# RG-LRU of a two-layer hybrid backbone: gate products in pairs of PSUM banks

## The diff under test

PSUM columns 2048 to 4095 (banks 4 to 7) become two pairs of banks. A turn now takes a pair: two gate products of one gate (column blocks 0 and 1, or 2 and 3), or both gates of column block 4, or two products g, or one product g alone, or the fifth product xb of the next block, which had bank 4 to itself. A full pair of one gate, or of g, is taken out by one activation of 1024 columns; column block 4 by two of 512. A turn waits until what was there two turns earlier has been taken out; where that was xb's last product, until VectorE's taps have read it. That product is made after all gates of the block and ahead of g; the conv activation, the taps and the cast do the 512 columns of the two short sequences ahead of the 2048.

```diff
--- before.py
+++ after.py
@@ -498,9 +498,19 @@
 
         return grid(banks[4 + hh])[:, 4 * (a % 2):4 * (a % 2) + 4, 16 * j:16 * j + 16]
 
-    def rg_turn(c, d, b, gt):
-
-        return 25 * c + (10 * d + 2 * b + gt if gt is not None else 20 + b)
+    def rg_pair(n):
+
+        return psum[:, 2048 + 1024 * (n % 2):2048 + 1024 * (n % 2 + 1)]
+
+    def rg_turn(kind, c, i=0):
+
+        if kind == "X":
+            return 14 * c - 3 if c else 0
+        return 14 * c + i + (1 if kind == "G" else 12 if c < 7 else 11)
+
+    def rg_short(c):
+
+        return rg_pair(rg_turn("X", c))[:, 0:512]
 
     def rg_s(L, c, d):
 
@@ -819,42 +829,50 @@
         def rg(p, L):
             turns = []
 
-            def turn(done):
+            def turn(sem, key):
 
                 n = len(turns)
-                if n >= 3:
-                    q.wait_ge(*sg["rg_taken"].at(turns[n - 3]))
-                turns.append(done)
-                return banks[5 + n % 3]
+                if n >= 2:
+                    q.wait_ge(*sg[turns[n - 2][0]].at(turns[n - 2][1]))
+                turns.append((sem, key))
+                return rg_pair(n)
 
             def xb(c, b):
                 if b == 0:
                     wait_w(q, ("rg", c))
-                if c >= 1:
-                    q.wait_ge(*sg["rg_xc"].at((c - 1, b // 4)))
-                mm8(banks[b], wslot["rg", c], 256 * (c // 2 % 2), 128, lambda k: hT_all[:, k, RG_BLOCKS[b]], sg["rg_xmm"].up((c, b)))
-
-            def gates(c, d, b):
-                q.wait_ge(*sg["rg_xcb"].at((c, b // 4)))
-                for gt in range(2):
-                    bk = turn((c, d, b, gt))
-                    pe.matmul(bk, lhsT=L.gw[c % 2][:, 2 * d + gt, :], rhs=L.xcb[:, RG_BLOCKS[b]], start=True, stop=True).then_inc(*sg["rg_gtmm"].up((c, d, b, gt)))
-
-            def g(c, b):
-                bk = turn((c, 0, b, None))
-                mm8(bk, wslot["rg", c], 256 * (c // 2 % 2) + 128, 128, lambda k: hT_all[:, k, RG_BLOCKS[b]], sg["rg_gmm"].up((c, b)))
-
-            for b in range(5):
+                if c >= 1 and b < 4:
+                    q.wait_ge(*sg["rg_xc"].at((c - 1, 0)))
+                bk = banks[b] if b < 4 else turn("rg_xc", (c, 1))[:, 0:512]
+                mm8(bk, wslot["rg", c], 256 * (c // 2 % 2), 128, lambda k: hT_all[:, k, RG_BLOCKS[b]], sg["rg_xmm"].up((c, b)))
+
+            def gates(c, d, i):
+
+                q.wait_ge(*sg["rg_xcb"].at((c, i // 4)))
+                bk = turn("rg_taken", (c, d, i, i // 4))
+                for h in range(2):
+                    gt, b = (i % 2, 2 * (i // 2) + h) if i < 4 else (h, 4)
+                    pe.matmul(bk[:, 512 * h:512 * (h + 1)], lhsT=L.gw[c % 2][:, 2 * d + gt, :], rhs=L.xcb[:, RG_BLOCKS[b]], start=True, stop=True).then_inc(*sg["rg_gtmm"].up((c, d, i, h)))
+
+            def g(c, i):
+                bk = turn("rg_taken", (c, 0, i, None))
+                for h in range(2 if i < 2 else 1):
+                    mm8(bk[:, 512 * h:512 * (h + 1)], wslot["rg", c], 256 * (c // 2 % 2) + 128, 128, lambda k: hT_all[:, k, RG_BLOCKS[2 * i + h]], sg["rg_gmm"].up((c, i, h)))
+
+            for b in (4, 0, 1, 2, 3):
+                if b == 4:
+                    wait_w(q, ("rg", 0))
                 xb(0, b)
             for c in range(8):
                 q.wait_ge(*sg[f"gw{c % 2}"].at(c))
                 for d in range(2):
-                    for b in range(5):
-                        gates(c, d, b)
-                        if c + 1 < 8 and (5 * d + b) % 2 == 1:
-                            xb(c + 1, (5 * d + b) // 2)
-                for b in range(5):
-                    g(c, b)
+                    for i in range(5):
+                        gates(c, d, i)
+                        if c + 1 < 8 and 5 * d + i in (1, 3, 5, 7):
+                            xb(c + 1, (5 * d + i) // 2)
+                if c + 1 < 8:
+                    xb(c + 1, 4)
+                for i in range(3):
+                    g(c, i)
 
         stages = dict(pre=pre, hgrn=hgrn, attn=attn, out=out, rg=rg)
         q.wait_ge(*sg["cbf"].at(0))
@@ -1090,13 +1108,13 @@
             def tap(c):
 
                 xc = L.xc[c % 2]
-                for s_, cols in ((0, slice(0, 2048)), (1, slice(2048, 2560))):
+                for s_, cols in ((1, slice(2048, 2560)), (0, slice(0, 2048))):
                     for b in (range(4) if s_ == 0 else (4,)):
                         q.wait_ge(*sg["rg_xmm"].at((c, b)))
                     if c >= 2:
                         q.wait_ge(*sg["rg_v"].at((c - 2, 1)))
                         q.wait_ge(*sg["rg_xcb"].at((c - 2, s_)))
-                    act.activation(out=xc[:, cols], in_=psum[:, cols], func=AF.Identity, scale=cw[:, 2, c:c + 1],
+                    act.activation(out=xc[:, cols], in_=psum[:, cols] if s_ == 0 else rg_short(c), func=AF.Identity, scale=cw[:, 2, c:c + 1],
                                    bias=vt[:, V_CB + c:V_CB + c + 1]).then_inc(*sg["rg_tap"].up((c, s_)))
 
             def tanh(c, d):
@@ -1108,17 +1126,22 @@
                     q.wait_ge(*sg["rg_mul"].at((c - 1, d)))
                 if c >= 2 and d == 0:
                     q.wait_ge(*sg["rg_y"].at(c - 2))
-                for b in range(5):
-                    for gt, dst in ((0, a), (1, u)):
-                        q.wait_ge(*sg["rg_gtmm"].at((c, d, b, gt)))
-                        act.activation(out=dst[:, RG_BLOCKS[b]], in_=banks[5 + rg_turn(c, d, b, gt) % 3], func=AF.Tanh, scale=0.5,
-                                       bias=gbh[:, d, gt, c:c + 1]).then_inc(*sg["rg_taken"].up((c, d, b, gt)))
-
-            def silu(c, b):
-                if b == 0 and c >= 1:
+                for i in range(4):
+                    gt, h = i % 2, i // 2
+                    q.wait_ge(*sg["rg_gtmm"].at((c, d, i, 1)))
+                    act.activation(out=(a, u)[gt][:, 1024 * h:1024 * (h + 1)], in_=rg_pair(rg_turn("G", c, 5 * d + i)), func=AF.Tanh, scale=0.5,
+                                   bias=gbh[:, d, gt, c:c + 1]).then_inc(*sg["rg_taken"].up((c, d, i, 0)))
+                for gt in range(2):
+                    q.wait_ge(*sg["rg_gtmm"].at((c, d, 4, gt)))
+                    act.activation(out=(a, u)[gt][:, 2048:2560], in_=rg_pair(rg_turn("G", c, 5 * d + 4))[:, 512 * gt:512 * (gt + 1)], func=AF.Tanh, scale=0.5,
+                                   bias=gbh[:, d, gt, c:c + 1]).then_inc(*sg["rg_taken"].up((c, d, 4, gt)))
+
+            def silu(c, i):
+                if i == 0 and c >= 1:
                     q.wait_ge(*sg["rg_y"].at(c - 1))
-                q.wait_ge(*sg["rg_gmm"].at((c, b)))
-                act.activation(out=L.gs[:, RG_BLOCKS[b]], in_=banks[5 + rg_turn(c, 0, b, None) % 3], func=AF.Silu).then_inc(*sg["rg_taken"].up((c, 0, b, None)))
+                n = 1024 if i < 2 else 512
+                q.wait_ge(*sg["rg_gmm"].at((c, i, n // 512 - 1)))
+                act.activation(out=L.gs[:, 1024 * i:1024 * i + n], in_=rg_pair(rg_turn("S", c, i))[:, 0:n], func=AF.Silu).then_inc(*sg["rg_taken"].up((c, 0, i, None)))
 
             def decay(c):
                 for d in range(2):
@@ -1138,15 +1161,15 @@
             tap(0)
             for c in range(8):
                 if c >= 1:
-                    for b in range(5):
-                        silu(c - 1, b)
+                    for i in range(3):
+                        silu(c - 1, i)
                 tanh(c, 0)
                 tanh(c, 1)
                 if c + 1 < 8:
                     tap(c + 1)
                 decay(c)
-            for b in range(5):
-                silu(7, b)
+            for i in range(3):
+                silu(7, i)
 
         stages = dict(pre=pre, hgrn=hgrn, attn=attn, out=out, rg=rg)
         q.wait_ge(*sg["vt"].at(0))
@@ -1509,8 +1532,8 @@
         def rg(p, L):
             def taps(c):
                 xc = L.xc[c % 2]
-                for s_, (t0, T, n) in enumerate(((0, 2048, 1), (2048, 256, 2))):
-                    xb = psum[:, t0:t0 + n * T].rearrange("p (s t) -> p s t", s=n)
+                for s_, t0, T, n, xb in ((1, 2048, 256, 2, rg_short(c)), (0, 0, 2048, 1, psum[:, 0:2048])):
+                    xb = xb.rearrange("p (s t) -> p s t", s=n)
                     xo = xc[:, t0:t0 + n * T].rearrange("p (s t) -> p s t", s=n)
                     q.wait_ge(*sg["rg_tap"].at((c, s_)))
                     for j, (o0, o1, i0, i1) in ((0, (2, T, 0, T - 2)), (1, (1, T, 0, T - 1)), (3, (0, T - 1, 1, T))):
@@ -1525,7 +1548,7 @@
 
                 u = L.u[c % 2][d]
                 q.wait_ge(*sg["rg_taken"].at((c, d, 4, 1)))
-                q.wait_ge(*sg["rg_xc"].at((c, 1)))
+                q.wait_ge(*sg["rg_xc"].at((c, 0)))
                 stt(u, u, 1.0, L.xc[c % 2], ALU.add, ALU.mult).then_inc(*sg["rg_v"].up((c, d)))
 
             def scans(c, d):
@@ -1553,7 +1576,7 @@
 
             def y(c):
                 q.wait_ge(*sg["rg_sum"].at(c))
-                q.wait_ge(*sg["rg_taken"].at((c, 0, 4, None)))
```

(5 more changed lines are left out.)

## The program it belongs to

```python
def odd_mixer(h, w_in, w_out, conv_w, conv_b, gate_w, gate_b, lam, s0):
    xb, g = jnp.split(h @ w_in, 2, axis=-1)
    xc = centred_dwconv(xb, conv_w, conv_b)            # width 4, per channel
    xblk = xc.reshape(B, T, H_C, BW_C)                 # 8 blocks of 128
    for d in range(2):                                 # forward, backward
        gates = jnp.einsum('bthi,ghij->gbthj', xblk, gate_w[d])
        gates = gates.reshape(2, B, T, W_C) + gate_b[d][:, None, None, :]
        r, i = jax.nn.sigmoid(gates[0]), jax.nn.sigmoid(gates[1])
        log_a = -RG_C * r * jax.nn.softplus(-lam[d])
        a = jnp.exp(log_a)
        u = jnp.sqrt(-jnp.expm1(2.0 * log_a)) * (i * xc)
        hs, h_fin = linear_recurrence(a, u, s0[:, d])
        ...
    y = (outs[0] + outs[1]) * jax.nn.silu(g)
    return y @ w_out, jnp.stack(finals, axis=1)
```

## The kernel as it stood

| | |
|---|---|
| median of three runs | 1429.06 us |
| the profiled execution: its time, span of its slowest core | 1430.18 us, 1428.6 us |
| spans of the eight cores | 1413.4 to 1428.6 us |
| mean granted TensorE clock, cores | 0.849 to 0.861 |
| busy over the span: PE, DVE, ACT, POOL | 939.7, 929.0, 894.6, 112.1 us |
| RG-LRU stretch, 1150 to 1200 us: PE, DVE, ACT busy | 30.74, 44.62, 40.28 of 50 us, clock 0.83 |
| the stretch 1000 to 1050 us: PE, DVE, ACT busy | 25.54, 40.40, 41.36 of 50 us, clock 0.77 |
| conv activations of successive blocks start at (128x512 one) | 992.66, 1035.03, 1077.43, 1120.81, 1162.98, 1206.25, 1250.06 us |

### One profiled run, no edit

How to read it: one execution, slowest core, us unless ns; L and a number is a source line. 1 busy time by engine, 2 the same in 40 slices (tenths; PEclk the granted TensorE clock), 3 DMA queues, 4 the chain that set the end, 5 groups by cost and what they waited for, 6 DMA issues and landing times.

```text
span 1428.6 us, 20589 instructions; the slowest of 8 cores (1413.4 to 1428.6 us)
## 1 busy us (share of the span) xinstructions
PE 939.7 (66%) x6375; PEld 447.9 (31%) x6481; DVE 929.0 (65%) x1468; ACT 894.6 (63%) x1387; POOL 112.1 (8%) x111
## 2 busy tenths in 40 slices
PE   0414697767868666878787859976655556643695
PEld 0212343433334332444343424432212222211242
DVE  3234476888878852546464556745798888897685
ACT  2435686978879672565656543436788887786132
POOL 0100000000000004000000100001122210110000
PEclk9955899989889788999998989998787888786698
DMA  9998003030300306314030548741111101001677
GB/s 283 282 279 284 34 5 38 2 41 1 34 9 5 34 9 103 24 11 69 6 66 1 148 104 248 210 154 15 19 19 18 19 1 19 4 0 73 207 235 236
DMA packets 103849, 119.67 MB, mean 84 GB/s; under 512 B 68896, under 2 KB 75200, under 8 KB 102592
## 3 DMA queue, kind: packets, MB, share of 16 engines
q1 hardware_dynamic: 41264, 97.38, 21.4%
q0 software_dynamic: 62480, 20.98, 13.6%
HBM read 109.42 MB, written 26.23 MB: 95 GB/s over the span
## 4 chain that ended last, share of the span: by engine, by line
PE 30%; ACT 19%; DVE 18%; issue 16%; DMA 12%; SPq 1%; POOLq 1%; DVEq 1%; ACTq 1%; POOL 0%
PE psum L545 10%; DMA phase<-w_mod 7%; DVE phase L1169 7%; DVE phase L1177 6%; PE psum L721 5%; PE psum L811 5%; PE psum L603 3%; ACT phase L1114 2%; DVE phase L1180 2%; ACT phase L982 2%; DMA y_all<-phase 2%; PE psum L841 2%; ACT phase L1136 2%; ACT phase L1127 1%; ACT phase L1060 1%
## 5 line engine op out<-in xcount | busy, mean ns | idle before, releaser
L545 PE MATMUL psum<-persist 128*128 128x512 bf16 x1237 | 324.6, 414 | 143.3 <-ACT phase L1121 121.8
L1169 DVE TENSOR_TENSOR phase<-psum,phase 128x512 f32<-128x512 f32 (+3 forms) x228 | 156.0, 704 | 154.0 <-ACT phase L1062 63.4
L545 PEld LDWEIGHTS psum<-persist 128*128 128x128 bf16 x1280 | 130.7, 105 | 312.6 <-issue 200.2
L721 PE MATMUL psum<-persist 128*128 128x512 bf16 x611 | 153.1, 398 | 33.3 <-POOLq L1699 10.7
L811 PE MATMUL psum<-phase,persist 128*128 128x512 bf16 x624 | 150.2, 392 | 27.8 <-DVE phase L1169 27.0
L871 ACT ACTIVATE phase<-phase 128x1024 bf16<-128x1024 f32 x60 | 63.3, 1054 | 136.7 <-DVE phase L1169 124.9
L1177 DVE SCALAR_TENSOR_TENSOR phase<-phase,psum 128x128 f32<-128x128 f32 x304 | 105.1, 346 | 37.9 <-PE psum L639 7.1
L1169 DVE TENSOR_TENSOR phase<-phase 128x1024 bf16<-128x1024 f32 (+5 forms) x76 | 109.4, 1448 | 29.8 <-ACT phase L1136 21.9
L1177 DVE SCALAR_TENSOR_TENSOR phase<-phase 128x512 bf16<-128x512 f32 (+3 forms) x84 | 97.3, 1182 | 40.0 <-ACT phase L1114 35.3
L1177 DVE SCALAR_TENSOR_TENSOR phase<-psum,persist,phase 128x256 bf16<-128x256 f32 (+2 forms) x128 | 106.7, 877 | 22.7 <-ACT phase L1099 13.0
L1114 ACT ACTIVATE phase<-psum,persist 128x512 f32<-128x512 f32 x160 | 96.5, 698 | 25.3 <-PE psum L841 25.3
(11 more groups left out here) (133 smaller groups left out, 1440.5 us busy)
## 6 DMA issues: line engine op xcount, KB each, us to landing
phase<-w_mod SPq DMA_DIRECT2D x24, 1024.0 KB, 17.4
phase<-xall SPq DMA_DIRECT2D x20, 1024.0 KB, 11.0
xres<-phase SPq DMA_DIRECT2D x10, 1024.0 KB, 8.7
phase<-xres SPq DMA_DIRECT2D x10, 1024.0 KB, 6.6
y_all<-phase SPq DMA_DIRECT2D x10, 1024.0 KB, 8.0
persist<-w_in_e POOLq DMA_DIRECT2D x32, 256.0 KB, 10.3
phase<-pm SPq DMA_DIRECT2D x4, 1280.0 KB, 8.0
persist<-w_in_o POOLq DMA_DIRECT2D x16, 256.0 KB, 5.1
```

The source lines that it names most:

```text
L545: ins = pe.matmul(out, lhsT=w[:, k, c0:c0 + n], rhs=rhs_of(k), start=k == 0, stop=k == 7)
L721: ins = pe.matmul(bk, lhsT=w[:, k, c0:c0 + 128], rhs=hT_all[:, k, t0:t0 + 512], start=k == 0, stop=k == 7)
L1169: return dve.tensor_tensor(out=out, in0=in0, in1=in1, op=op)
```

## On the chip

Faster: a run takes 1.4% less time than it did.

The changed kernel takes 1410.45 us, the median of four runs (1409.38 to 1413.22), against 1428.99 us for the kernel before; the ratio is 0.9863, 95% interval 0.9823 to 0.9902. The forecast was 1412.

A forecast was written before the change was run, and what follows sets the result against it. ScalarE was taken to bound the RG-LRU, with TensorE where ScalarE waits for it; 2.3 us for each of six blocks, 14, plus about 3.5 in the first and last, near 17.5 us less, gave 1412 us, range 1403 to 1426.

The forecast's parts named there:

- What bounds the stage: RG-LRU: ScalarE sets the order, one channel block every 42 to 44 us, and TensorE where ScalarE waits for it.
- The SiLU part: SiLU of a block: eight late matmuls remain in place of sixteen, 6.35 us becomes about 5.0, 1.3 less.
- The tanh part: Tanh rounds of a block: 3.25 us becomes about 2.63, less about 1.0 new idle before conv; net 0.9 less.
- The sum: Whole RG-LRU: 2.3 us for each of six blocks, 14, and about 3.5 in first and last; near 17.5 us.
- The activations' width: ScalarE's tanh round: 1024-column activations should take 1.09 us each, 2.18 a round; TensorE's 2.63 us is longer.
- The other side: RG-LRU blocks: tightly coupled turns, 0.4 us more a round, conv's wait 2 us; block 0.3 us longer, 1431 us; no own chance.
- VectorE fits: RG-LRU blocks: VectorE's 38 us of work a block fit into the new 40.5 us or so.

## Afterwards

### Why the prediction was right

The main cause: a fourth bank in the turns of the gates and of g lets TensorE run four products ahead and not three. With four single banks, 512-column activations and the changed order, the kernel took 1399.48 us; with the wait set to three products and nothing else changed, 1437.81 us, 38 us more: ScalarE's waits for gate products and for late products g grew from 7.2 and 18.8 us to 24.8 and 36.1. The changed kernel gets most of this by its two pairs, 1410.45 us. Against the kernel before (1428.99 us) the gain is smaller, 18.5 us. The two pairs give up some 11 us against four single banks, and the change also puts conv's 512 columns of the short sequences first: put alone into the kernel before, that order made the RG-LRU blocks, from the first conv activation to the last square root, 8.4 us longer (349.39 us in place of 340.96).

- **What bounds the stage** was read rightly: ScalarE in order, and TensorE where ScalarE waits for it. Before, ScalarE waited 35.6 us for late products of g (the projection that SiLU takes) and 25.3 us for gate products in the RG-LRU phase; after, 22.8 and 17.6 us, and some 7.5 us new ahead of the conv activation, for the fifth conv product.
- **The SiLU part** was to go from 6.35 to about 5.0 us, 1.3 less. It takes 5.44 us in each of the seven blocks after the first, and before it took 6.35 to 7.99 us, 7.31 in the mean of the six that precede the last: 1.87 us less. Two sizes were off in opposite directions and partly cancel, which is luck. The block that was read was the shortest of all. And the eight late matmuls take 3.57 us, not 3.1: their starts lie 0.43 us apart, the lower of the clock's two levels (1.2 GHz), after 13.5 us in which TensorE had nothing to do; at 2.4 GHz eight take 1.89 us. With TensorE kept busy by 32 unused matmuls the granted clock rose from 0.82 to 0.95, the eight took 1.89 us and the kernel 1401.44 us. The Trainium skill, "TensorE: Matmul & The Clock Gate", in the section "Wait — 56ns, not 53.3ns?", gives 426.7 and 215.7 ns from start to start for 512 columns, cold and warm; this trace agrees, with 0.43 us and, from the 32 unused matmuls and the eight, (7.07 - 1.89)/24 = 0.216 us.
- **The tanh part** was to gain 0.9 us: rounds of 2.63 us that TensorE sets in place of 3.25, less a new wait of 1.0 us ahead of the conv activation. TensorE's rounds are 2.59 us and the new wait is 1.08 us. From the end of the SiLU to the conv activation it was 15.20 us in every block and is 14.12 to 14.86, 14.59 in the mean: 0.61 us less. The first round after the SiLU is where the rest stayed: in the block shown its first four gate products run at the lower clock (2.06 us, where four take 1.03 in the later rounds), and over the six blocks ScalarE waited 0.67 to 1.36 us ahead of the second round, against 0.53 ahead of a later one.
- **The sum.** Six blocks at 2.48 us (from 42.90 to 40.42 us in the mean) are 14.9, the first block gave 2.76 and the last 1.94: 19.6 us in that stretch, 18.5 by the medians; 17.5 were forecast. The forecast carried 2.3 us a block, though its two parts, 1.3 and 0.9, make 2.2; and its 3.5 us for the first and the last block came without a working, where 4.7 were measured. The first block has no SiLU; its gain is that of its tanh rounds, 17.52 to 12.57 us of tanh, less conv's wait of 0.97 and a start 1.1 us later.
- **The activations' width** was put into ScalarE's round (2.18 us in place of 2.42), with TensorE's as the longer one. That holds: with the pairs kept and every one taken out by two activations of 512 columns the kernel took 1408.88 and 1414.09 us, as the changed one. The change does take 8.3 us off ScalarE's busy time (894.6 to 886.3 us); with the narrow activations ScalarE is busy for that time and waits that much less, and only in the last block, where TensorE has no conv products to make, is the tanh 1.2 us longer.
- **The other side,** two deep turns that couple the engines so that conv's wait is 2 us and each round loses a signal, did not come about, but its root is real: the pairs cost some 11 us against four single banks (1410.45 and 1399.48 us). A pair is given back only when 1024 columns are out, so the SiLU part is 0.43 us longer in a block, and conv's wait 0.57 us (1.08 in place of 0.51), since its product waits for a whole pair.
- **VectorE fits**, as forecast: between blocks its wait for the square root grew from 1.86 us to 2.19 to 2.94. With four single banks it has hardly any slack left, with 48.53 us busy of 50.

Shown by runs: the number of products ahead, the late matmuls (sixteen again with the activations unchanged: 1419.84 us), the low clock's price and the small part of the width. The order of conv, put alone into the kernel before, gave 1441.64 us in one run, with the blocks of every core 8 to 9 us longer; its size rests on that run and its trace. Whether the pairs could keep conv's old order was not tried.

### What to carry to other kernels

Where one engine fills PSUM banks and another empties them, count how many products can be ready when the emptying engine comes back from other work; each missing one is made late, and here, after 13.5 us in which TensorE was idle, at the low clock (eight matmuls in 3.57 us in place of 1.89). Wider activations shorten an engine's busy time, but paid here only where that engine, and not the one that fills, set the round: about 1 us, in the last block. With the same banks, small turns in a ring gave more here (1399.48 us) than large turns in pairs (1410.45 us), since a bank comes back sooner.

### What the runs showed of the hardware

- Of activations of 512 columns from PSUM, one behind another, each further one took 0.57 us where it was a tanh with a per-partition bias (four in 2.42 us, a single one 0.71), and 0.49 us where it was a SiLU without one (four in 2.07 us, a single one 0.60). The Trainium skill, "ScalarE: Activation LUTs", under "What ACT_TABLE_LOAD costs", gives 280 ns + 0.833 ns a column with one bias pointer, about 93 ns less without, and an overlap of 93 ns back to back; worked out for 512 columns that is an estimate of 0.61 and 0.52 us from one to the next, 6 to 8% above the trace.
- TensorE's level does not follow from the idle time ahead alone: in the kernel with the extra matmuls, the sixteen matmuls of the first two g products took 6.42 us in one block, after 3.69 us without work, and 4.89 us in another, after 5.94 us; in the changed kernel they took 3.61 us, after 1.49 us without work.
- GpSimd's cast of 2048 columns took 1.90 us in the old order and takes 4.35 us in the new one, where it falls beside VectorE's product of two SBUF tensors (2.81 us); in the old order the cast of 512 columns fell there, and took 3.07 us in place of 0.61. Nothing waits for it in the changed kernel. The Trainium skill, "SBUF — State Buffer", in "Who interferes with whom", states that a VectorE instruction with two SBUF inputs contends with a GpSimd instruction that reads SBUF; the trace agrees. With four single banks VectorE's next such product begins while that cast still runs in five of six blocks, and takes 3.59 to 4.51 us there in place of 2.83.
